# A hybrid mLSTM and gated-delta layer: two levels of the block inverse for nine chunks in one group, diagonal blocks on 32 columns, two late loads moved, new orders of the engines

## What was changed

At levels 8 and 16 z, t and e now treat all nine chunks in one instruction (VectorE, ScalarE, GpSimd) or one group of products (TensorE). The diagonal blocks are cut out and summed on 32 columns a chunk instead of 128. The transposes named turn, between levels 32 and 64, are gone: the product e of level 32 gives the one off-diagonal block a second time, transposed, and an operation named y on VectorE spreads the diagonal ones. The first two fill units are loaded through the ring. GpSimd's first low part waits for the first convolution. All order lists are new. The core of the diff, with one of eleven lists shown:

```diff
-FILLS = UNITS_3[:3 * KT]
+FILLS, EARLY = UNITS_3[:3 * KT], 2
+UNITS_2 += FILLS[:EARLY]
+UNITS_3 = UNITS_3[EARLY:]
+N_LATE = len(FILLS) - EARLY
...
     "pe": turn("""
-        k.0.0 gram.1 r.8 gram.0 gram.2 k.0.1 k.0.2 u.8 k.0.3 k.1.0 s.8 k.1.1 k.1.2 rep.0 rep.1 u.0 qb s.0 k.1.3
-        r.1 k.2.0 u.1 k.2.1 s.1 k.2.2 k.2.3 r.2 z.3.0 z.3.1 z.3.2 v.0.0 u.2 v.0.1 s.2 e.3.1 e.3.2 e.3.0 r.3 v.0.2
-        v.0.3 u.3 z.4.2 z.4.1 z.4.0 s.3 v.1.0 v.1.1 r.4 e.4.1 e.4.0 e.4.2 u.4 v.1.2 s.4 v.1.3 z.5.1 r.5 z.5.0
-        z.5.2 e.5.1 v.2.0 norm_k.0 u.5 e.5.0 e.5.2 v.2.1 s.5 turn.0 turn.1 turn.2 r.6 norm_k.1 norm_k.2 u.6 qa
-        norm_q z.6.1 z.6.2 z.6.0 s.6 v.2.2 r.7 vt.2 qk u.7 e.6.2 e.6.0 e.6.1 kt.1 s.7 vt.1 kt.2 v.2.3 vt.0 kt.0"""),
+        gram.1 k.0.0 r.8 k.0.1 gram.2 gram.0 k.0.2 u.8 k.0.3 s.8 qb u.0 rep.1 rep.0 s.0 k.1.0 k.1.1 r.1 k.1.2 u.1
+        k.1.3 s.1 k.2.0 r.2 k.2.1 u.2 v.0.0 s.2 k.2.2 k.2.3 r.3 z.3.0 v.0.1 u.3 v.0.2 s.3 v.0.3 r.4 qa v.1.0 u.4
+        e.3.0 v.1.1 s.4 v.1.2 r.5 z.4.0 norm_k.0 norm_k.1 norm_k.2 e.4.0 norm_q u.5 v.1.3 s.5 z.5.0 z.5.2 z.5.1
+        r.6 v.2.0 u.6 v.2.1 e.5.2 e.5.0 e.5.1 s.6 v.2.2 r.7 z.6.2 z.6.0 qk vt.2 vt.0 u.7 z.6.1 e.6.2 e.6.0 kt.0
+        s.7 kt.1 e.6.1 v.2.3 kt.2 vt.1"""),
     "act": turn("""
...
+            NBOB = NBO[:, 0:QB]
...
+                for u in FILLS[:EARLY]:
+                    load(u)
...
-                for u in UNITS_3[NR3:len(FILLS)]:
+                for u in UNITS_3[NR3:N_LATE]:
...
+                pool.wait_ge(cv.sem, cv.upto((0, 0, W - 1)))
                 make_lo(pool, ("kb", 1))
...
-                            out = Z[:, 3 * t:3 * t + 3, :].rearrange("p c (m two s) -> p c m two s", two=2, s=s)[:, :, :, 1, :]
-                            src = halves(IDB[:], s)[:, :, 1, :].unsqueeze(1).to_broadcast([P, 3, QB // (2 * s), s])
+                            out = Z[:].rearrange("p c (m two s) -> p c m two s", two=2, s=s)[:, :, :, 1, :]
+                            src = halves(IDB[:], s)[:, :, 1, :].unsqueeze(1).to_broadcast([P, NCH, QB // (2 * s), s])
...
+                    source = ring if u in FILLS[:EARLY] else blocks
...
-                    w, out = blocks.block(u), FL.bank(u)[:, 0:OWN]
+                        pe.wait_ge(source.landed(u), 16 * source.nth(u))
+                    w, out = source.block(u), FL.bank(u)[:, 0:OWN]
                     for k in (2 * q, 2 * q + 1):
                         ins = pe.matmul(out, w[:, k, :], HOWN[:, k, HALO:HO], start=(k == 0), stop=(k == KT - 1))
...
-                        for i in range(3):
-                            c = 3 * t + i
+                        levels_of_32 = name in ("z", "e") and x[0] < LEVELS - 2
+                        for i in range(NCH if levels_of_32 else 3):
+                            c = i if levels_of_32 else 3 * t + i
...
-                            elif name == "turn":
-                                ins = pe.transpose(bank[0:H, half], e[0:H, c * L:c * L + H], ident[0:H, 0:H])
...
+                                if name == "e":
+
+                                    r1, o = slice(QB, HB), slice(i * QB, i * QB + QB)
+                                    ins = pe.matmul(bank[r1, o], E32[r1, c, :], Z[r1, c, :], start=True, stop=True)
...
-                                ins = act.activation(chunks(third(e, t)[r])[:, :, b * HB + QB:b * HB + HB],
-                                                     chunks(PB.bank(slot)[r, 0:3 * QB], QB), ACT.Copy)
+                                act.activation(chunks(third(e, t)[r])[:, :, b * HB + QB:b * HB + HB],
+                                               chunks(PB.bank(slot)[r, 0:3 * QB], QB), ACT.Copy)
+                            r = slice(QB, HB)
+                            ins = act.activation(chunks(third(DM, t)[r])[:, :, 0:QB], chunks(PB.bank(slot)[r, 0:3 * QB], QB),
+                                                 ACT.Copy)
...
+                        dve.wait_ge(PB.took(("vt", h, c // 3)), PB.nth(("vt", h, c // 3)))
...
-                        dve.tensor_tensor(chunks(DM[:]), chunks(AT[:]), times(NBO[:], NCH), ALU.mult).then_inc(dch.sem, 1)
+                        for q in range(P // QB):
+                            r = slice(q * QB, q * QB + QB)
+                            ins = dve.tensor_tensor(E32[r], chunks(AT[r])[:, :, r], NBOB[r].unsqueeze(1).to_broadcast([QB, NCH, QB]),
+                                                    ALU.mult)
...
-                                          DM[:].rearrange("p (c b i) -> p c i b", b=NB8, i=S8), AX_X, ALU.add).then_inc(dch.sem, 1)
+                                          E32[:].rearrange("p c (b i) -> p c i b", i=S8), AX_X, ALU.add).then_inc(dch.sem, 1)
...
-                        out = Z[:, 3 * t:3 * t + 3, :].rearrange("p c (m two s) -> p c m two s", two=2, s=s)[:, :, :, 0, :]
+                        out = Z[:].rearrange("p c (m two s) -> p c m two s", two=2, s=s)[:, :, :, 0, :]
                         mask = SMB[:, l - LOW, :].rearrange("p (m s) -> p m s", s=s)
-                        dve.tensor_tensor(out, PB.bank(slot)[:, 0:3 * QB // 2].rearrange("p (c m s) -> p c m s", c=3, s=s),
-                                          mask.unsqueeze(1).to_broadcast([P, 3, QB // (2 * s), s]), ALU.mult).then_inc(PB.took(slot), 1)
+                        dve.tensor_tensor(out, PB.bank(slot)[:, 0:NCH * QB // 2].rearrange("p (c m s) -> p c m s", c=NCH, s=s),
+                                          mask.unsqueeze(1).to_broadcast([P, NCH, QB // (2 * s), s]), ALU.mult).then_inc(PB.took(slot), 1)
                     elif name == "t":
...
-                        dve.transpose(D32[:, 3 * t:3 * t + 3, :].rearrange("p c x -> p (c x)"),
-                                      E32[:, 3 * t:3 * t + 3, :].rearrange("p c x -> p (c x)")).then_inc(dm.sem, 1)
+                        dve.transpose(D32[:].rearrange("p c x -> p (c x)"), E32[:].rearrange("p c x -> p (c x)")).then_inc(dm.sem, 1)
...
+                    elif name == "y":
+
+                        t = x[0]
+                        dve.wait_ge(dm.sem, dm.upto((h, LEVELS - 2, 0)))
+                        out = chunks(third(DM, t))[0:HB, :, 0:HB].rearrange("p c (q x) -> p c q x", x=QB)
+                        dve.tensor_tensor(out, D32[0:HB, 3 * t:3 * t + 3, :].unsqueeze(2).to_broadcast([HB, 3, 2, QB]),
+                                          QM[0:HB, 0:2].unsqueeze(1).unsqueeze(3).to_broadcast([HB, 3, 2, QB]),
+                                          ALU.mult).then_inc(spread.sem, 1)
```

More of the change, by code:

```diff
@@ L111 @@
+        k.1.3 s.1 k.2.0 r.2 k.2.1 u.2 v.0.0 s.2 k.2.2 k.2.3 r.3 z.3.0 v.0.1 u.3 v.0.2 s.3 v.0.3 r.4 qa v.1.0 u.4
+        e.3.0 v.1.1 s.4 v.1.2 r.5 z.4.0 norm_k.0 norm_k.1 norm_k.2 e.4.0 norm_q u.5 v.1.3 s.5 z.5.0 z.5.2 z.5.1
+        r.6 v.2.0 u.6 v.2.1 e.5.2 e.5.0 e.5.1 s.6 v.2.2 r.7 z.6.2 z.6.0 qk vt.2 vt.0 u.7 z.6.1 e.6.2 e.6.0 kt.0
+        s.7 kt.1 e.6.1 v.2.3 kt.2 vt.1"""),
     "act": turn("""
-        u.8 tap_v own place_k.0 out.8 rep.0 rep.1 u.0 place_q u.1 place_k.1 place_k.2 u.2 tap_k e.3.0 e.3.1
@@ L113 @@
-        decay_q e.3.2 high_k u.3 silu_v silu_q e.4.1 u.4 e.4.2 place_v.0 e.4.0 silu_k e.5.1 log_k.0 u.5 e.5.0
-        e.5.2 turn.0 turn.1 turn.2 log_k.1 log_k.2 u.6 norm_q place_v.1 rows.2 rows.0 rows.1 norm_k u.7 e.6.2
-        e.6.0 e.6.1 qa decayed_k.1 decay.1 decayed_k.2 decayed_k.0 decay.2 decay.0 out.7 high_v place_v.2"""),
+        u.8 tap_v out.8 u.0 rep.0 place_k.0 rep.1 u.1 decay_q own place_k.1 u.2 place_q place_k.2 tap_k u.3 high_k
+        silu_v silu_q u.4 e.3.0 silu_k log_k.0 log_k.1 place_v.0 log_k.2 e.4.0 u.5 norm_q u.6 norm_k e.5.2 e.5.0
@@ L116 @@
+        e.5.1 place_v.1 rows.0 rows.2 rows.1 u.7 qa e.6.0 e.6.2 decayed_k.0 decayed_k.1 e.6.1 high_v decay.1
+        decayed_k.2 place_v.2 out.7 decay.2 decay.0"""),
     "dve": turn("""
-        r.8 gram.1 gram.0 gram.2 diagonal sum s.8 rep conv_v.1 own row.1 row.2 row.3 s.0 row.4 r.1 row.5 row.6
-        row.7 s.1 spread first_t conv_v.2 z.3.2 r.2 z.3.0 z.3.1 conv_v.3 s.2 conv_q t.4.0 t.4.1 r.3 t.4.2 conv_k.1
-        z.4.0 z.4.2 s.3 z.4.1 conv_k.2 r.4 conv_k.3 t.5.2 x.2 t.5.1 s.4 t.5.0 z.5.1 x.1 z.5.0 r.5 z.5.2 x.0 s.5
@@ L120 @@
-        r.6 z.6.1 s.6 z.6.0 z.6.2 r.7 beta_v.2 qk decay.1 s.7 beta_v.1 decay.2 beta_v.0 decay.0"""),
+        gram.1 r.8 own gram.2 gram.0 diagonal sum s.8 rep conv_v.1 s.0 conv_v.2 row.1 r.1 row.2 row.3 row.4 s.1
+        row.5 r.2 row.6 row.7 spread first_t s.2 conv_v.3 r.3 conv_q z.3.0 conv_k.1 s.3 conv_k.2 r.4 conv_k.3
+        t.4.0 s.4 z.4.0 r.5 t.5.0 x.2 s.5 z.5.2 r.6 z.5.1 z.5.0 x.0 y.2 y.0 x.1 s.6 y.1 r.7 z.6.2 z.6.0 qk
+        beta_v.2 beta_v.0 z.6.1 decay.0 s.7 decay.2 decay.1 beta_v.1"""),
@@ L121 @@
     "pool": turn("""
-        identity.3.0 identity.3.1 identity.3.2 identity.4.0 identity.4.1 identity.4.2 low_k unit_q unit_k
-        decayed_q low_v"""),
+        identity.3.0 identity.4.0 unit_q low_k unit_k decayed_q low_v"""),
 }
@@ L126 @@
     "pe": turn("""
[L127 to L135, removed]
```

(91 more changed lines are left out.)

## What the kernel has to compute

```python
def _gated_delta(q, k, v, g, beta, S0):
    gam = jnp.cumsum(gc, axis=-1)
    decay = jnp.exp(jnp.where(lower, gam[..., :, None] - gam[..., None, :], -jnp.inf))
    kb = kc * bc[..., None]
    m_kk = jnp.where(strict, jnp.einsum('nbhid,nbhjd->nbhij', kb, kc) * decay, 0.0)
    a_mat = m_kk + jnp.eye(L, dtype=m_kk.dtype)
    rhs = jnp.concatenate([vc * bc[..., None], kb * jnp.exp(gam)[..., None]], axis=-1)
    sol = lax.linalg.triangular_solve(a_mat, rhs, left_side=True, lower=True, unit_diagonal=True)
    w_v, w_k = sol[..., :DV], sol[..., DV:]
    ...
    def step(S, inp):
        wv, wk, qkx, qd, kd, gl = inp
        u = wv - jnp.einsum('bhld,bhde->bhle', wk, S)
        o = jnp.einsum('bhld,bhde->bhle', qd, S) + jnp.einsum('bhlj,bhje->bhle', qkx, u)
        S = S * gl[..., None, None] + jnp.einsum('bhld,bhle->bhde', kd, u)
        return S, o
...
def _layer(...):
    mix = jax.nn.sigmoid(gate_a) * (ha.astype(x.dtype) @ w_pa) + jax.nn.sigmoid(gate_b) * (hb.astype(x.dtype) @ w_pb)
    x = x + mix @ w_out
    u = _rmsnorm(x, g_ffn) @ w_up
    x = x + jnp.square(jax.nn.relu(u)) @ w_down
    x = x + jax.nn.sigmoid(_rmsnorm(x, g_ple) @ w_pg) * (p @ w_pp)
```

## The kernel as it stood

| what | value |
|---|---|
| time, median of three | 876.31 us |
| profiled execution, its time | 877.0 us |
| profiled execution, span of the slowest core (3) | 875.3 us |
| spans of the eight cores | 867.9 to 875.3 us |
| granted TensorE clock, core 3 and the other cores | 0.984; 0.986 to 0.992 |
| TensorE busy | 823.9 us (94%) |
| VectorE busy | 420.3 us (48%) |
| ScalarE busy | 379.8 us (43%) |
| GpSimd busy | 129.0 us (15%) |

### Its profile

One profiled execution on the slowest core, in us unless ns is written; L12 is line 12 of the kernel. 1 busy time (PEld: TensorE's weight loads), 2 busy tenths in 40 slices (PEclk: granted clock), 3 DMA queues, 4 the chain that ended last, 5 costly groups with the idle time before them and its releaser, 6 DMA issues.

```text
span 875.3 us, 20833 instructions; the slowest of 8 cores (867.9 to 875.3 us)
## 1 busy us (share of the span) xinstructions
PE 823.9 (94%) x8709; PEld 774.8 (89%) x8709; DVE 420.3 (48%) x1027; ACT 379.8 (43%) x939; POOL 129.0 (15%) x169
## 2 busy tenths in 40 slices
PE   4698999998999999999999999899999999999996
PEld 2498998897899999999999999889997999999996
DVE  0768260035767685878758685554224221110004
ACT  3842363126664837566574746426246012110023
POOL 2122024022131112213121110100010000000000
PEclk9899999999999999999999999989999999999999
DMA  8211174351120102112111200656783787886870
GB/s 247 83 49 49 45 214 148 128 153 45 51 75 28 55 26 78 52 51 55 51 31 51 77 5 2 204 189 224 260 280 112 239 265 241 291 285 216 285 210 26
DMA packets 36277, 113.30 MB, mean 129 GB/s; under 512 B 4104, under 2 KB 11152, under 8 KB 35800
## 3 DMA queue, kind: packets, MB, share of 16 engines
q1 hardware_dynamic: 31992, 107.31, 37.9%
q10 hardware_dynamic: 4192, 4.65, 1.7%
HBM read 109.17 MB, written 2.77 MB: 128 GB/s over the span
## 4 chain that ended last, share of the span: by engine, by line
PE 80%; DVE 9%; ACT 4%; issue 2%; DMA 2%; POOL 1%; ACTq 0%; DVEq 0%; SPq 0%; POOLq 0%
PE bank L1926 18%; PE bank L1197 15%; PE bank L360 6%; PE bank L1270 5%; PE bank L630 5%; PE bank L652 4%; PE bank L1232 2%; PE bank L1227 2%; DVE inv L1675 2%; PE bank L1230 2%; DVE g L1678 2%; PE bank L1315 2%; PE bank L1252 2%; PE bank L1345 1%; PE bank L1348 1%
## 5 line engine op out<-in xcount | busy, mean ns | idle before, releaser
L1197 PE MATMUL bank<-h_hi,w_lo 128*128 128x344 f32 x384 | 133.7, 348 | 0.0
L1197 PE MATMUL bank<-h_hi,w_hi 128*128 128x344 f32 x384 | 122.8, 320 | 0.0
L1197 PE MATMUL bank<-h_lo,w_hi 128*128 128x344 f32 x384 | 122.5, 319 | 0.0
L1926 PE MATMUL bank<-normed,late_block 128*128 128x136 f32 x640 | 75.1, 279 | 1.2 <-DVE normed L2241 0.7
L1926 PEld LDWEIGHTS bank<-normed,late_block 128*128 128x128 f32 x640 | 74.4, 190 | 1.8 <-DVE normed L2241 0.9
L1197 PEld LDWEIGHTS bank<-h_hi,w_lo 128*128 128x128 f32 x384 | 72.4, 189 | 1.1
L1197 PEld LDWEIGHTS bank<-h_lo,w_hi 128*128 128x128 f32 x384 | 72.5, 189 | 0.1
L1197 PEld LDWEIGHTS bank<-h_hi,w_hi 128*128 128x128 f32 x384 | 72.2, 188 | 0.0
L1270 PE MATMUL bank<-h_own,late_block 128*128 128x136 f32 x384 | 57.0, 290 | 3.5 <-DMA late_block<-in_blocks 3.5
L1926 PE MATMUL bank<-u_squared,late_block 128*128 128x136 f32 x512 | 59.5, 279 | 0.0
L1926 PEld LDWEIGHTS bank<-u_squared,late_block 128*128 128x128 f32 x512 | 59.4, 190 | 0.0
(11 more groups left out here) (368 smaller groups left out, 1778.3 us busy)
## 6 DMA issues: line engine op xcount, KB each, us to landing
late_block<-in_blocks SPq DMA_DIRECT2D x130, 512.0 KB, 5.3
block<-in_blocks SPq DMA_DIRECT2D x49, 512.0 KB, 4.5
x<-in_x_cols SPq DMA_DIRECT2D x3, 1376.0 KB, 14.4
decays<-decay_rows ACTq DMA_DIRECT2D x21, 192.0 KB, 3.3
x_rows<-in_x_rows SPq DMA_DIRECT2D x8, 448.0 KB, 4.0
own_rows_all<-own_decay_rows SPq DMA_DIRECT2D x1, 580.0 KB
decays<-decay_rows SPq DMA_DIRECT2D x3, 192.0 KB, 6.7
x_own<-in_x_cols SPq DMA_DIRECT2D x1, 544.0 KB, 6.8
```

The lines of the kernel that those rows point to most:

```text
L1197: ins = pe.matmul(bank[:, 0:GW], w[:, s, k, :], x[:, k, o], start=(k == 0 and i == 0), stop=(k == KT - 1 and i == 2))
L1926: ins = pe.matmul(bank[:, 0:OWN], w[:, k, :], rhs[:, k, :], start=(start and k == 0), stop=(stop and k == KT - 1))
```

## Expected

TensorE was taken to bound the kernel, busy 823.9 of 875.3 us. Savings of 3 + 2.7 + 4, near 10 us, less 2 us for the new orders, gave 868 us, between 861 and 876.

## Measured

Run time went up by 3.7%.

The changed kernel takes 909.55 us (median of five runs), the kernel before 876.31 us beside it: a ratio of 1.0369, 95% interval 1.0334 to 1.0405, so 3.7% slower. The profiled execution took 909.15 us.

What follows compares the result with a forecast made beforehand.

Steps and rivals of the forecast that it cites:

- The step that failed: Allowance for the new order lists: products standing before unready data, extra copies and spreads from level 16 to 64; 2 us taken off.
- The rival: Levels 8 to 64: ending each on all nine chunks opens some 2 us of wait in seven turns; about 882 us; slower 0.10.
- TensorE's own saving: Every head: nine 64-column transposes go, nine more 32-column products come; about 0.35 us a head, 3 us over eight.
- The diagonal blocks: VectorE before the replication product: 2.58 and 2.38 us become about 2.5 together; 2.5 to 3 us counted.
- The last head: Two units there ahead cover TensorE's 3.5 us wait for the first late block; its low clock should go too; 4 us counted.

## Afterwards

### Why the prediction was wrong

**The main cause of the slowdown is that the new orders moved GpSimd's work onto VectorE's spreads.** With only two order items put back, the low part of the next key weights before the scaling of q on GpSimd, and the norm of the next keys behind the copies of level 32 on ScalarE, the changed kernel runs at 0.9826 of the kernel before (861 to 862 us), in place of 1.0369 (909.55 us). The two items cost 1.0369 / 0.9826, or 5.5%; without them the change is a gain. With the item on ScalarE alone put back the ratio was 1.0053 (1.0005 to 1.0100), with the one on GpSimd alone 1.0212 (1.0014 to 1.0409). Both lie above the 0.9826 (0.9784 to 0.9868) of both together, so each item costs time by itself. Laid on the spreads of the old kernel, about 4.9 us of GpSimd's work in each of six turns cost 2.1% there.

**How the loss comes about.** The spreads x and y, which copy the small blocks of the inverse into place, read two operands from SBUF. Beside GpSimd they took 1.74 us and, for two y, 2.83 us, where 0.55 and 0.61 us are enough. The scan's state update stands behind them on VectorE, so TensorE waited 16.7 us for it in six waits of up to 3.1 us, where the kernel before had none. After one of the waits of 3.1 us the granted clock was at 0.50 and 0.69 in the next two stretches of 5 us, by estimate 4 us more. With only the norm of the keys put back, another pair collided: the sums for the decays on VectorE and the low part of the value weights on GpSimd, 3.05 us where 0.88 us are enough, and the gram products of TensorE waited 8.5 us for it in four waits.

**The turns add up.** GpSimd's first copy of level 16 marks a turn. From head 0 to head 6 it takes 526.44 - 228.41 = 298.0 us in the kernel before, 561.77 - 234.07 = 327.7 us in the changed one, and 521.47 - 230.74 = 290.7 us with both items put back. The first difference, 29.7 us, is nearly all of the 31.6 us between the spans. A turn is 49.7, 54.6 and 48.5 us. The three stretches, in the same order (length; TensorE, its weight loads, VectorE, ScalarE and GpSimd busy; granted clock; DMA):

```profile
228.41:526.44 298.03, 292.94 (x4077) 274.64 (x4078) 217.74 (x523) 179.94 (x484) 67.82 (x72) 1.00 0.16 50
234.07:561.77 327.70, 309.25 (x4141) 289.01 (x4142) 226.55 (x515) 177.37 (x461) 58.71 (x49) 0.92 0.15 49
230.74:521.47 290.73, 288.33 (x4141) 271.25 (x4142) 206.13 (x515) 177.36 (x461) 53.17 (x49) 0.99 0.16 55
```

Between the last two are 37.0 us. TensorE's idle time is 16.0 us of them (18.4 against 2.4 us); 15.1 us of it was for the state in five of the six turns, and 3.3 us, behind the same spreads, in the first. The other 21 us are busy time (309.3 against 288.3 us) for the same 4141 products, at a granted clock of 0.92 against 0.99.

**The step that failed.** The prediction took off 2 us for all that the new orders might do. It counted the new spreads as extra work on the chain from level 16 to level 64, and never asked what GpSimd would be doing beside them. Against the run with the two items put back, that cost 37 us in six turns. The diff showed it: the low part had changed places with the scaling of q, and the norm of the keys stood ahead of level 32. The trace of before held the price too: the steps of the convolution on VectorE, which also read two operands from SBUF, averaged 1.51 us for the keys and 1.28 us for the values, of the same form. One step of the keys that lay beside GpSimd's low part of the weights, from 378.97 us on, took 1.84 us; the next one, with GpSimd still, took 1.28 us.

**The rival was named for the wrong reason.** The prediction gave 882 us to waits of 2 us per turn, from levels that end on all nine chunks at once. Waits of 2.9 to 3.3 us did open in six turns and one of 1.6 us in the last, but with those nine-chunk groups left in place they went away. It also put no fallen clock behind them: the longer busy time is 21 of the 37 us.

**TensorE's own saving** (3 us from the transposes) can't be read apart. TensorE is busy 810.6 us with both items put back, 13.3 us less than before, of which by estimate 2.6 us are the clock (0.987 against 0.984); how much of the rest the transposes gave, these runs do not show. The whole change is then worth some 15 us, where 8 were forecast, so a term or several were sized too small.

**The diagonal blocks**, now cut out on 32 columns a chunk, were sized well: 2.46 us where 2.5 was estimated, against 2.30 + 2.36 us before by the means of the groups, and the wait behind them fell from 3.7 to 0.6 us.

**The last head** (two units loaded ahead through the ring, to cover the wait for the first late block) was right in mechanism: the wait of 3.5 us for the first late block is gone. In the changed kernel much of the gain was lost in the same head, to gaps of 2.6 and 0.9 us that the profile does not name, with the clock at 0.50 again from 625 to 630 us. With the two items put back the gaps there were 1.9 and 0.6 us.

### What to carry to other kernels

When an order list changes, lay the engines' timelines side by side and look for VectorE instructions with two SBUF operands under GpSimd's work; a semaphore view shows no dependency there, and VectorE counts the blocked time as busy. An engine that bounds the kernel can pay for a short wait twice, once in the wait and once in the clock behind it. Before judging a large reordering, run it with the few items put back that set when GpSimd works.

### What the runs showed of the hardware

A short wait does not always cost the clock. In the changed kernel the clock fell after every one of the seven waits, the last of them 1.6 us long. In the run with only the low part of the key weights put back before the scaling of q, core 3 had seven such waits of 1.5 to 1.6 us, and the clock stayed at 1.00 after three of them and fell after four. In the old kernel with the low part laid on its spreads it fell after three of six waits of 1.3 to 1.4 us. Two of the seven, alike in length (windows of 5 us of core 3):

```profile
345.00:350.00 5.00, 3.36 (x66) 2.85 (x55) 4.55 (x8) 2.68 (x11) 3.33 (x3) 1.00 0.00 0
350.00:355.00 5.00, 5.00 (x52) 4.53 (x51) 3.84 (x12) 2.67 (x11) 0.00 (x0) 1.00 0.37 121
...
500.00:505.00 5.00, 3.36 (x45) 2.85 (x34) 4.45 (x7) 2.51 (x10) 3.21 (x3) 1.00 0.02 5
505.00:510.00 5.00, 5.00 (x35) 4.66 (x35) 2.65 (x7) 1.02 (x4) 0.00 (x0) 0.51 0.36 117
```

What makes the difference these runs do not show. So the loss is not in proportion to the wait: in the same execution core 0 and core 3 each waited 9.4 us for the state, in six waits of up to 1.6 us, and core 3 took 879.6 us at a clock of 0.969, core 0 901.6 us at 0.933.

The Trainium skill, in "TensorE: Matmul & The Clock Gate", section "HAM oscillation — how this bites in real kernels", describes a loop whose waits (there for a DMA) throttle the array anew at each step. The turns of the changed kernel do that: of the six waits of 2.9 to 3.3 us, five have a window of 5 us at 0.50 behind them, and the one that ended at 469 us one at 0.66. The waits of 1.5 to 1.6 us above did it in four cases of seven.

When GpSimd has several instructions in a row, a VectorE instruction with two operands in SBUF gets in between two of them and GpSimd is held in turn: the product of q and its decays took 0.85 us beside the spreads and 0.45 us alone.
